# The first feed-forward pass works on rows times the norm's weight and applies the rsqrt to its products, and its first weight slots come in parts

### Which function is being tuned?

```python
def rmsnorm(x, g):
    y = x * rsqrt(mean(x * x, axis=-1, keepdims=True) + EPS)
    return y * g

def swiglu(x, w_gate, w_up, w_down):
    return (silu(x @ w_gate) * (x @ w_up)) @ w_down

x = x + 0.5 * swiglu(rmsnorm(x, ffn1_norm), ffn1_w_gate, ffn1_w_up, ffn1_w_down)   # D_MODEL 1024, D_FF 2816
# then pooling and chunked attention, gates, w_out, and a second SwiGLU of the same size
```

### What does the change do?

VectorE writes `hs` of pass 0 as `x` times the norm's weight, without the rsqrt (`gained`), as each pair of chunks lands. The rsqrt is multiplied in later: into the gate product ahead of the silu (`t`), and into the silu's result (`w`), which is then multiplied with the unscaled up product (`a`). The rsqrt of the halo is kept in `Pt`. The first two slots are loaded in four parts with a semaphore each; part 0 of slot 0 is issued at once, its other parts after the third pair of halo chunks, slot 1 after the second pair of chunks of the other half, and slots 2 to 4 behind it. The first slot is worked block by block for the halo, the squares of the halo are summed behind the first block, and then all four blocks are worked together, chunk by chunk, for the other half; after it the halves alternate. TensorE makes 40 matmuls of ones, 128 columns wide, ahead of all that. In the diff, lines of "..." stand for what is left out.

```diff
 VROW = 768
+WARM = 40
...
 PASS_SUBS = {0: (0, 1), 1: (0,), 2: (0, 1), 3: (0, 1), 4: (0, 1)}
-PASS_HEAD = {0: 4, 1: 0, 2: 2, 3: 2, 4: 2}
+PASS_HEAD = {0: 0, 1: 0, 2: 2, 3: 2, 4: 2}
 NORM_UP = {0: ("G1H", "G1A1"), 1: ("G1A0",), 2: ("G3A0", "G3A1"), 3: ("G1B0", "G1B1"), 4: ("G3B0", "G3B1")}
...
+        def scale_ap(nid):
+            return Pt[:, 1, :].bitcast(F32) if nid == "G1H" else r_ap(half_of(nid))
...
         s_ring = [semaphore(f"slot{i}") for i in range(RING_SLOTS)]
-        s_head = semaphore("slot_head")
+        s_part = [[semaphore(f"slot{i}_part{c}") for c in range(4)] for i in range(2)]
         s_xh = [semaphore(f"x_halo{i}") for i in range(4)]
...
+            e.dma_start(out=cvt[:], in_=cvd).then_inc(s_cst, 16)
             for kp in range(4):
...
                             in_=xTv[:, 2 * kp:2 * kp + 2, 0:512]).then_inc(s_xh[kp], 16)
-            e.dma_start(out=cvt[:], in_=cvd).then_inc(s_cst, 16)
-            q.wait_ge(s_head, 16)
+            q.wait_ge(s_part[0][2], 16)
             for kp in range(4):
...
                             in_=xTv[:, 2 * kp:2 * kp + 2, 1024:1536]).then_inc(s_xa[kp], 16)
-            q.wait_ge(s_ring[3], 16)
+            q.wait_ge(s_ring[4], 16)
             e.dma_start(out=biasT[:].rearrange("p h q -> p (h q)"), in_=btd).then_inc(s_bia, 16)
...
-            o, size = SLOT_OFF[SLOT_LIST[next(slots)][1]]
-            h = size // 2
-            q.wait_ge(s_xh[1], 16)
-            e.dma_start(out=ring[:, 0, 0:h], in_=wst[:, o:o + h]).then_inc(s_head, 16)
-            e.dma_start(out=ring[:, 0, h:size], in_=wst[:, o + h:o + size]).then_inc(s_ring[0], 16)
-            load(2)
-            q.wait_ge(s_xa[0], 16)
-            load(1)
-            q.wait_ge(s_ring[3], 16)
-            load(1)
+            def load_part(k, c):
+                o = SLOT_OFF[SLOT_LIST[k][1]][0] + 1024 * c
+                e.dma_start(out=ring[:, k, 1024 * c:1024 * (c + 1)],
+                            in_=wst[:, o:o + 1024]).then_inc(s_part[k][c], 16)
+            load_part(0, 0)
+            q.wait_ge(s_xh[2], 16)
+            for c in range(1, 4):
+                load_part(0, c)
+            q.wait_ge(s_xa[1], 16)
+            for c in range(4):
+                load_part(1, c)
+            next(slots)
+            next(slots)
+            load(3)
             load(SLOT_NO["A", "WO1"] + 4 - RING_SLOTS)
...
+            def first_slot():
+                blocks = [("gate", 0, "t"), ("up", 0, "a"), ("gate", 1, "t"), ("up", 1, "a")]
+                for c, (which, j, by) in enumerate(blocks):
+                    b, before = BANK.take((which, 0, j, 0), (DV, (by, 0, j, 0)))
+                    emptied(before)
+                    q.wait_ge(s_part[0][c], 16)
+                    for kc in range(8):
+                        q.wait_ge(s_dve, DV.at("h", "G1H", kc))
+                        ins = t.matmul(bank_ap(b), ring[:, 0, c * 1024 + kc * 128:c * 1024 + (kc + 1) * 128],
+                                       hs[:, kc, 0:512], start=(kc == 0), stop=(kc == 7))
+                    ins.then_inc(s_mm, MM.did(which, 0, j, 0))
+                    if c == 0:
+                        for kc in range(8):
+                            sum_chunk("G1H", kc)
+                banks = []
+                for which, j, by in blocks:
+                    work, done = (which, 0, j, 1), (DV, (by, 0, j, 1))
+                    if (which, j) in (("up", 0), ("gate", 1)):
+                        b = 5 if which == "up" else 6
+                        BANK.found[work] = b
+                        fixed(b, done)
+                    else:
+                        b, before = BANK.take(work, done)
+                        emptied(before)
+                    banks.append(b)
+                for kc in range(8):
+                    q.wait_ge(s_dve, DV.at("h", "G1A1", kc))
+                    for c, (which, j, _) in enumerate(blocks):
+                        ins = t.matmul(bank_ap(banks[c]), ring[:, 0, c * 1024 + kc * 128:c * 1024 + (kc + 1) * 128],
+                                       hs[:, kc, 512:1024], start=(kc == 0), stop=(kc == 7))
+                        if kc == 7:
+                            ins.then_inc(s_mm, MM.did(which, 0, j, 1))
+                    if kc >= 2:
+                        sum_chunk("G1A1", kc - 2)
+                MM.so_far("slot", 0)
+                sum_chunk("G1A1", 6)
+                sum_chunk("G1A1", 7)
             def first_side():
-                for lo, hi in ((0, 0), (0, 0), (0, 0), (0, 3), (3, 6), (6, 8)):
-                    for kc in range(lo, hi):
-                        sum_chunk("G1A1", kc)
-                    yield
-                for _ in range(16 + 8 - 6):
+                for _ in range(20):
                     yield
...
             def up(p, side, after_first=None):
-                for n, (jp, s) in enumerate(up_order(p)):
+                for jp, s in up_order(p):
+                    if p == 0 and jp == 0:
+                        continue
                     ph = f"GU{PASS_F[p]}_{jp}"
...
                         j = 2 * jp + jj
-                        for which, by in (("gate", (AC, ("silu", p, j, s))), ("up", (DV, ("a", p, j, s)))):
+                        gate_by = (DV, ("t", p, j, s)) if p == 0 else (AC, ("silu", p, j, s))
+                        for which, by in (("gate", gate_by), ("up", (DV, ("a", p, j, s)))):
                             b, before = BANK.take((which, p, j, s), by)
                             emptied(before)
-                            if p == 0 and n == 0 and jj == 0:
-                                q.wait_ge(s_head, 16)
-                                k = 0
+                            base = (jj * 2 + (which == "up")) * 1024
+                            k = SLOT_NO[p, ph]
+                            if k == 1:
+                                q.wait_ge(s_part[1][base // 1024], 16)
                             else:
-                                k = weights(p, ph)
-                            base = (jj * 2 + (which == "up")) * 1024
+                                weights(p, ph)
                             for kc in range(8):
...
             q.wait_ge(s_dve, DV.at("ones"))
-            for kc in range(8):
-                sum_chunk("G1H", kc)
+            for _ in range(WARM):
+                ones(bank_ap(7, 128), ones_bf[:], True, True)
+            first_slot()
             up(0, first_side())
...
-                r = half_of(nid)
+                r = scale_ap(nid)
                 q.wait_ge(s_mm, MM.at("sum", nid, 7))
...
                 if nid in SCALE_FREE:
-                    q.wait_ge(s_dve, DV.at("h", SCALE_FREE[nid], 7))
-                e.activation(out=r_ap(r), in_=bank_ap(stat_bank(nid)), func=AF.Ln, scale=1.0 / D,
+                    q.wait_ge(s_dve, DV.at(*SCALE_FREE[nid]))
+                e.activation(out=r, in_=bank_ap(stat_bank(nid)), func=AF.Ln, scale=1.0 / D,
                              bias=epst[:, 0:1]).then_inc(s_act, AC.did("ln", nid))
                 q.wait_ge(s_act, AC.at("ln", nid))
-                e.activation(out=r_ap(r), in_=r_ap(r), func=AF.Exp, scale=-0.5).then_inc(s_act, AC.did("r", nid))
+                e.activation(out=r, in_=r, func=AF.Exp, scale=-0.5).then_inc(s_act, AC.did("r", nid))
...
             def first_side():
                 yield
-                yield
-                for lo, hi in ((0, 3), (3, 6), (6, 8)):
-                    for kc in range(lo, hi):
-                        q.wait_ge(s_xa[kc // 2], 16)
-                        square(xs_ap(kc, 1), "G1A1", kc, (MM, ("sum", "G1A1", kc)))
+                for kc in range(8):
+                    q.wait_ge(s_xa[kc // 2], 16)
+                    square(xs_ap(kc, 1), "G1A1", kc, (MM, ("sum", "G1A1", kc)))
+                scale("G1A1")
+                for _ in range(5):
                     yield
-                scale("G1A1")
-                yield
                 yield from scale_far("G1A0", 24 - 6)
...
                         emptied(before)
-                        q.wait_ge(s_mm, MM.at("gate", p, j, s))
-                        e.activation(out=ftmp[:, i, :], in_=bank_ap(BANK.of("gate", p, j, s)),
-                                     func=AF.Silu).then_inc(s_act, AC.did("silu", p, j, s))
+                        if p == 0:
+                            q.wait_ge(s_dve, DV.at("t", p, j, s))
+                            src = ftmp[:, i, :]
+                        else:
+                            q.wait_ge(s_mm, MM.at("gate", p, j, s))
+                            src = bank_ap(BANK.of("gate", p, j, s))
+                        e.activation(out=ftmp[:, i, :], in_=src, func=AF.Silu).then_inc(s_act, AC.did("silu", p, j, s))
                         if after_first is not None:
...
             q.wait_ge(s_dve, DV.at("eps"))
-            e.activation(out=tmp16[:, 0:2], in_=epst[:], func=AF.Square).then_inc(s_act, AC.did("first"))
```

(53 more changed lines are left out.)

### What does the profiler show before the change?

The page is one execution under the profiler, slowest core; times in us unless marked ns, Lnnn a source line. Parts: engine busy times, 40 slices in busy tenths (PEclk is TensorE's granted clock), DMA queues, the critical chain, the costliest instruction groups (busy, mean ns, idle before and its releaser), DMA issues.

```text
span 1508.3 us, 20127 instructions; the slowest of 8 cores (1504.4 to 1508.3 us)
## 1 busy us (share of the span) xinstructions
PE 1477.1 (98%) x7574; PEld 669.1 (44%) x7574; DVE 550.4 (36%) x880; ACT 461.3 (31%) x696; POOL 99.6 (7%) x157
## 2 busy tenths in 40 slices
PE   5999999999999999999999999999999999999997
PEld 2444444444444444444444444444444444444445
DVE  2323325112536565222335322224626556122124
ACT  3313112211357635123122311112358534111112
POOL 0000000001000004000000000000000004000000
PEclk9999999999999999999999999999999999999999
DMA  9853345998640443633353983344430642442323
GB/s 196 190 102 60 58 86 97 191 176 146 106 85 2 75 94 93 111 76 67 58 129 72 188 221 58 56 77 83 83 63 2 105 91 47 95 80 47 61 52 112
DMA packets 32478, 142.85 MB, mean 95 GB/s; under 512 B 2816, under 2 KB 5248, under 8 KB 21888
## 3 DMA queue, kind: packets, MB, share of 16 engines
q0 software_dynamic: 18000, 115.09, 43.4%
q1 hardware_dynamic: 14384, 26.48, 5.5%
HBM read 248.25 MB, written 8.39 MB: 170 GB/s over the span
## 4 chain that ended last, share of the span: by engine, by line
PE 93%; DMA 3%; DVE 2%; ACT 1%; issue 1%; POOL 0%; DVEq 0%; SPq 0%; ACTq 0%; POOLq 0%
PE ps L585 44%; PE ps L601 22%; PE ps L515 10%; PE ps L703 7%; PE ps L766 4%; PE ps L749 3%; DMA xs<-xT 2%; PE ps L725 2%; DMA ring<-wst 1%; PE ps L519 1%; DVE hs L1159 1%; PE ps L648 1%; PE ps L664 0%; PE ps L789 0%; DVE xs L1426 0%
## 5 line engine op out<-in xcount | busy, mean ns | idle before, releaser
L585 PE MATMUL ps<-hs,ring 128*128 128x512 bf16 x3168 | 689.3, 380 | 4.5 <-DMA ring<-wst 4.1
L585 PEld LDWEIGHTS ps<-hs,ring 128*128 128x128 bf16 x3168 | 309.9, 98 | 381.4 <-issue 10.4
L601 PE MATMUL ps<-areg,ring 128*128 128x512 bf16 x1518 | 331.9, 380 | 0.0
L1225 DVE TENSOR_TENSOR areg<-ftmp,ps 128x512 bf16<-128x512 f32 x198 | 135.6, 687 | 520.6 <-PE ps L585 487.9
L953 ACT ACTIVATE ftmp<-ps 128x512 f32<-128x512 f32 x198 | 118.2, 597 | 505.2 <-PE ps L585 505.1
L601 PEld LDWEIGHTS ps<-areg,ring 128*128 128x128 bf16 x1518 | 148.9, 98 | 179.1 <-issue 1.9
L457 POOL DMA_DIRECT2D ring<-wst x123 | 65.0, 529 | 1310.0 <-PE ps L585 616.3
L895 ACT ACTIVATE sqt<-xs 128x512 bf16<-128x512 f32 x105 | 65.2, 629 | 277.6 <-DVE xs L1239 233.7
L515 PE MATMUL ps<-areg,ring 128*128 128x512 bf16 (+1 forms) x544 | 117.0, 367 | 0.0
L1239 DVE SCALAR_TENSOR_TENSOR xs<-ps,xs 128x512 f32<-128x512 f32 x69 | 47.6, 690 | 155.7 <-PE ps L601 155.7
L703 PE MATMUL ps<-hs,ring 128*128 128x512 bf16 x384 | 83.9, 379 | 0.0
(11 more groups left out here) (91 smaller groups left out, 733.4 us busy)
## 6 DMA issues: line engine op xcount, KB each, us to landing
ring<-wst POOLq DMA_DIRECT2D x81, 1024.0 KB, 9.8
ring<-wst POOLq DMA_DIRECT2D x40, 704.0 KB, 6.7
xs<-xT SPq DMA_DIRECT2D x3, 2048.0 KB, 24.1
outT<-xs SPq DMA_DIRECT2D x12, 512.0 KB, 22.6
areg<-xT SPq DMA_DIRECT2D x3, 1536.0 KB, 9.0
xs<-xT SPq DMA_DIRECT2D x8, 512.0 KB, 13.4
outT<-xs SPq DMA_DIRECT2D x8, 256.0 KB, 2.6
ring<-wst POOLq DMA_DIRECT2D x2, 512.0 KB, 8.9
```

The lines of the kernel that those rows point to most:

```text
L585: ins = t.matmul(bank_ap(b), ring[:, k % RING_SLOTS, base + kc * 128:base + (kc + 1) * 128], hs[:, kc, cols], start=(kc == 0), stop=(kc == 7))
L601: ins = t.matmul(bank_ap(b), ring[:, sl, j * 128:(j + 1) * 128], a_ap(j, s), start=(j == 0), stop=(j == NJ - 1))
L1225: e.tensor_tensor(out=a_ap(j, s), in0=ftmp[:, TMP.of("silu", p, j, s), :], in1=bank_ap(BANK.of("up", p, j, s)), op=ALU.mult).then_inc(s_dv ...
```

### How long did it take before?

| what | value |
|---|---|
| time before, median of 3 runs | 1510.83 us (1509.44 to 1729.73) |
| profiled execution, its own time | 1509.86 us |
| span of its slowest core (core 3) | 1508.3 us; the cores span 1504.4 to 1508.3 us |
| PE busy | 1477.1 us, 98% of the span |
| DVE, ACT, POOL busy | 36%, 31%, 7% |
| chain that ended last, by engine | PE 93%, DMA 3%, DVE 2%, ACT 1%, issue 1% |
| moved in the first 37.7 us | 196 GB/s (bytes written, a weight slot is 1.0 MB) |
| HBM read over the span | 248.25 MB, 170 GB/s |

### What did the forecast say?

It took transfers, then TensorE, to bind the changed stretch: first slot done at 31 us plus 139 us of work ends the pass at 170, not 178 us. That 8 us gain takes 1510 to 1502.5 us, range 1496 to 1509.

### What happened to the run time?

Run time stayed within half a per cent, up by 0.37%.

The median went from 1510.42 to 1516.52 us, of seven executions each; the ratio is 1.0037, 95% interval 1.0026 to 1.0049. The ratio leaves out the executions (one before, three after) in which the cores of one die were granted a lower clock. The change made the kernel slower by about 6 us. The profiled execution took 1516.25 us.

What follows compares the result with a forecast made beforehand.

Steps and rivals of the forecast that it cites:

- Transfers bound the start, TensorE the rest, and what follows only shifts: Where the change acts, transfers bind first and TensorE afterwards; what follows the first pass is TensorE-bound and only shifts.
- The second rows are there at about 28 to 30 us: First pass: the second 512 rows, given way over slots 2 and 3, land at about 28 to 30 us.
- The first slot is done for both halves at about 31 us: First pass: work on the first weight slot ends at about 31 us, with the second slot there by then.
- each chunk worked as it arrives: First pass: the change works on each chunk as it arrives and removes the first products' wait on the rsqrt.
- every matmul at full speed: First pass: a matmul costs 0.216 us; 704 of them and 21 sums of squares take about 157 us.
- Nothing to stall after: After the first slot nothing stalls: 640 matmuls and 5 sums remain, 139 us.
- The five rotating banks: Tiles of the first pass: five rotating PSUM banks cover short delays of VectorE's chain; no size given.
- VectorE's chain for a tile fits, narrowly: Each tile: VectorE's chain takes about 3.0 us with hand-offs, against 16 matmuls, 3.45 us.
- the other side: If each tile's chain takes 3.8 us, TensorE waits 0.3 us on 44 tiles, 13 us: 1516 us; no separate chance.
- the end of the pass at 170 us: The first pass ends at 170 rather than 178 us, 8 us less.

### Why was the prediction wrong?

It forecast 1502.5 us, 8 us less; the kernel took 6 us more. In what follows the halves are the halo's 512 rows and the second 512 rows of the first pass, a tile is 128 feed-forward columns of one half, a slot holds the weights of two tiles, and the join is the rsqrt multiplied into a tile's products. The steps of the forecast in turn:

1. **Transfers bound the start, TensorE the rest, and what follows only shifts: right for the kernel before and for what follows, but not for the start of the changed pass.** The pass ends 6.8 us later and the span is 6.4 us longer, so only the pass moved. In it the two long waits behind the first block of products, 4.2 and 3.6 us, were ended by VectorE and not by a transfer.
2. **"The second rows are there at about 28 to 30 us": right.** Their four pairs landed at 24.4 to 29.8 us on the profiled core, where the kernel before had the first pair at 34.9 us.
3. **The first slot is done for both halves at about 31 us: this step failed.** It was done at 40.1 us. The forecast had each chunk worked as it arrives, so that next to nothing is left at the last landing. But TensorE got its first chunk only at 28.7 us, with all 40 matmuls of the second half still to do (32 products and 8 sums), 8.6 us at 0.216 us each. It waited because VectorE writes the second rows after its two halo tiles and reached them at 28.05 us, 3.7 us after the first pair had landed. And the forecast reckoned every matmul at full speed: behind the 4.2 us without work the granted clock was 0.50, which is 1.2 GHz, and the 40 matmuls took 11.4 us. With four of the eight chunks of rows and three of their squares put one tile earlier and nothing else changed, the slot was done at 37.4 us, without the slow stretch on the profiled core, and the kernel took 1513.05 us.
4. **"Nothing to stall after": this step failed, too.** With the join, a half's PSUM banks are held until its rsqrt exists. That of the second half came 2.8 us after its last sum (table load 1.28, Ln 0.69, Exp 0.63, hand-offs), and then two tiles had to pass (a second table load of 1.28 for the silu among them), up to 50.66 us. TensorE had only the halo half of the next slot to fill the time, 32 matmuls to 47.2 us, and stood for 3.6 us, then ran 1.7 us longer at the lower clock. The five rotating banks, named as cover for short delays, did not cover this one. With the sums of the second half moved ahead, nothing else changed, the wait was 1.0 us and the kernel took 1512.78 us.
5. **VectorE's chain for a tile fits, narrowly: right.** Its steps took 0.69, 0.63, 0.69 and 0.69 us. After the second wait VectorE starts a tile each 2.91 us (the first scalings of two tiles at 47.67 and 50.58 us), while TensorE brings one in 3.45 us. The slower time named as the other side, 1516 us, was met by chance: the reason given there was a load of every tile, and with the join alone in the old order the kernel took 1511.48 us, ratio 1.0008 with an interval that includes 1.

The forecast put the end of the pass at 170 us and it came at 185.15. Of these 15 us, 9.1 are the first slot (2.8 of them the lower clock), 3.6 the bank wait and 1.7 the clock behind it; 0.7 us are not accounted for.

**Main cause of the measured outcome.** In the new order the joined tiles and the second half stand in each other's way. The old order gave TensorE four slots of halo products, 128 matmuls or 27.6 us, between the start and the first use of the second half; the new one goes to the second half after one slot, where its rows stand behind joined tiles on VectorE (4.2 us wait), and its sums, rsqrt and tiles stand behind its products (3.6 us wait), with the lower clock after each. Rows and sums moved earlier together, with join, order and parts of slots all kept, gave 1508.39 us, ratio 0.9986 (0.9976 to 0.9996): 8.1 us of the change's time were these two waits and their clock, more than the whole loss. That the join alone costs nothing is measured (1511.48 us); what the new order would do without it is not.

What remains of the change is worth about 2 us, not 8: even then the first slot ends at 35.4 us and not at 31, because TensorE gets the first chunk at 26.2 us and has 8.6 us of matmuls to do then, and 1.0 us of bank wait is left.

On the table loads the Trainium skill, "ScalarE: Activation LUTs", section "Table sets: the hidden batching unit", says that activations should be batched by table set and that Ln and Exp can share one. The trace agrees: one load of 1.28 us ahead of Ln and none ahead of Exp, and another ahead of the silu.

On the clock the Trainium skill, "TensorE: Matmul & The Clock Gate", section "HAM oscillation — how this bites in real kernels", says that a TensorE that waits long enough for data starts again at a throttled clock. The trace of the kernel after agrees: behind empty stretches of 4.2 and 3.6 us the granted clock was 0.50 and 0.66; with the sums moved ahead, behind one of 1.0 us, it was 1.00. With the rows written earlier it agrees on six cores of eight: on the other two the clock was 1.00 behind 3.6 us.

### What carries over to other kernels?

Deferring a scale past a matmul takes it off the path to the matmul, but puts it on the path that frees the matmul's output: count how long PSUM banks are held until the scale exists, and how much other work TensorE has meanwhile. When work is to start as its data lands, ask which engine handles the data first and read its program order at that moment, since data that has landed can still wait behind tiles of another half; what then starts late has all its work still to do. Before a reordering is given up, look whether the waits are those of the reordering or of the place of a few instructions in it: here two small moves turned 6 us of loss into 2 us of gain.

### What did the runs show of the hardware?

What a wait of TensorE costs beyond its length differs from core to core. With the change, the bank wait of 3.6 us cost 1.7 us more at the lower clock on seven cores and 1.4 on the eighth (on the profiled core 344 matmuls in 76.11 us, against 74.42 us behind a wait of 1.0 us). With the rows written earlier the same wait of 3.6 us cost between nothing and 2.9 us: on cores 5 and 6 the granted clock stayed at 1.00 behind it, on core 4 it was 0.50. So no single length of wait can be read from these runs as the one that brings the lower clock: in that kernel a wait of 2.6 us on core 2 was followed by 0.50, and three waits of up to 1.4 us on core 4, 3.3 us together, left it at 1.00 (25 to 35 us).

The table load of the silu began only when its input was there, 0.4 us after the first scaling had ended (43.86 to 44.24 us), although ScalarE had been idle since 43.1 us, so its 1.28 us lay on the chain.
